# Gate arithmetic, setup steps and the way into DeltaNet put in another order in a two-layer diffusion backbone

**Trace summary.** The page is one execution under the profiler, slowest core; times in us unless marked ns, Lnnn a source line. Parts: engine busy times, 40 slices in busy tenths (PEclk is TensorE's granted clock), DMA queues, the critical chain, the costliest instruction groups (busy, mean ns, idle before and its releaser), DMA issues.

```text
span 3045.0 us, 42164 instructions
## 1 busy us (share of the span) xinstructions
PE 2771.4 (91%) x16424; PEld 2235.0 (73%) x16424; DVE 1008.1 (33%) x1758; ACT 1083.5 (36%) x1846; POOL 913.4 (30%) x418
## 2 busy tenths in 40 slices
PE   6899999767679679899999997999979998999999
PEld 4788888666665468688888885778756665768887
DVE  2655520374757500211111114221335663021111
ACT  3343331436366321421111224332445556152221
POOL 2122232343436362232323223222200004334443
PEclk8999999878789889899999998999989998999999
DMA  6344443203020141112122113343352220222222
GB/s 246 125 155 154 154 157 129 110 22 115 22 84 15 66 149 56 42 55 70 57 68 68 50 49 128 131 149 115 104 186 63 63 63 28 97 69 97 97 97 83
DMA packets 111033, 288.26 MB, mean 95 GB/s; under 512 B 9904, under 2 KB 41136, under 8 KB 104624
## 3 DMA queue, kind: packets, MB, share of 16 engines
q1 hardware_dynamic: 95920, 265.91, 25.9%
q10 hardware_dynamic: 14976, 20.45, 1.9%
HBM read 239.27 MB, written 47.05 MB: 94 GB/s over the span
## 4 chain that ended last, share of the span: by engine, by line
PE 82%; DVE 7%; ACT 4%; issue 3%; POOL 3%; DMA 1%; SPq 0%; POOLq 0%; DVEq 0%; ACTq 0%
PE ps L503 19%; PE ps L504 19%; PE ps L505 19%; PE ps L1169 3%; PE ps L1145 3%; PE ps L1157 2%; PE ps L1135 1%; PE ps L1074 1%; PE ps L880 1%; DVE ps L2189 1%; PE ps L577 1%; PE ps L593 1%; DVE Vall L2193 1%; PE ps L1045 1%; PE ps L1047 1%
## 5 line engine op out<-in xcount | busy, mean ns | idle before, releaser
L485 POOL TENSOR_TENSOR Wl<-raws,Wh 128x2048 fp32r<-128x2048 f32 (+3 forms) x140 | 599.8, 4285 | 1696.0 <-ACT Wh L479 1696.0
L503 PE MATMUL ps<-Hh,Wh 128*128 128x512 f32 x2144 | 763.4, 356 | 32.0 <-DVE Hl L2048 15.6
L504 PE MATMUL ps<-Hl,Wh 128*128 128x512 f32 x2144 | 756.0, 353 | 0.0
L505 PE MATMUL ps<-Hh,Wl 128*128 128x512 f32 x2144 | 750.6, 350 | 0.0
L503 PEld LDWEIGHTS ps<-Hh,Wh 128*128 128x128 f32 x2144 | 408.5, 191 | 113.1 <-issue 37.1
L505 PEld LDWEIGHTS ps<-Hh,Wl 128*128 128x128 f32 x2144 | 407.5, 190 | 57.1
L504 PEld LDWEIGHTS ps<-Hl,Wh 128*128 128x128 f32 x2144 | 409.0, 191 | 51.5
L479 ACT ACTIVATE Wh<-raws 128x2048 fp32r<-128x2048 f32 (+3 forms) x140 | 247.5, 1768 | 429.9 <-PE ps L505 398.5
L2397 DVE SCALAR_TENSOR_TENSOR xT<-ps,mod,xT 128x512 f32 x96 | 60.6, 659 | 493.2 <-PE ps L505 493.2
L2414 DVE TENSOR_TENSOR hdb<-sgb,ps 128x768 f32<-128x768 f32 (+1 forms) x44 | 36.1, 821 | 499.9 <-PE ps L505 499.9
L2134 DVE SCALAR_TENSOR_TENSOR ybuf<-ubuf,vec,ybuf 128x770 f32<-128x770 f32 x144 | 169.9, 1180 | 56.8 <-ACT ybuf L1327 42.4
(11 more groups left out here) (341 smaller groups left out, 4473.4 us busy)
## 6 DMA issues: line engine op xcount, KB each, us to landing
raws<-in_slabs SPq DMA_DIRECT2D x234, 512.0 KB, 4.5
ada<-in_ada SPq DMA_DIRECT2D x32, 1024.0 KB, 5.1
adb<-in_ada SPq DMA_DIRECT2D x16, 1024.0 KB, 5.5
chunks<-obuf ACTq DMA_DIRECT2D x52, 256.0 KB, 2.0
chunks<-obuf ACTq DMA_DIRECT2D x52, 128.0 KB, 1.9
chunks<-ebuf SPq DMA_DIRECT2D x17, 384.0 KB, 2.6
mst<-mix SPq DMA_DIRECT2D x16, 384.0 KB, 4.8
raws<-in_slabs SPq DMA_DIRECT2D x16, 384.0 KB, 3.8
```

The lines of the kernel that those rows point to most:

```text
L485: nc.gpsimd.tensor_tensor(Wl[n % 2][:, 0:w], raw[n % 2][:, 0:w], Wh[n % 2][:, 0:w].bitcast(f32), ALU.subtract).then_inc(sig("slab_lo"), 1)
L503: nc.tensor.matmul(o, lhs(c)[0], rhs(c, t0, t1)[0], start=(s == 0), stop=False)
L504: nc.tensor.matmul(o, lhs(c)[0], rhs(c, t0, t1)[1], start=False, stop=False)
L505: last = nc.tensor.matmul(o, lhs(c)[1], rhs(c, t0, t1)[0], start=False, stop=(s == k - 1))
```

**Starting point.**

- median of 3 runs: 3047.39 us
- the profiled execution's own time: 3046.74 us
- its span: 3045.0 us
- TensorE (PE) busy: 2771.4 us, 91%
- VectorE, ScalarE, GpSimd busy: 1008.1, 1083.5, 913.4 us
- mean granted TensorE clock: 0.947
- setup, 0 to 77 us: TensorE busy: 12.86 + 5.33 + 32.80 us
- 77 to 120 us: TensorE busy: 35.09 us
- 120 to 540 us: TensorE busy: 420.00 us
- 540 to 562, 562 to 600 us: TensorE busy: 19.66, 25.64 us

**Task.**

```python
p = h @ w_in                                   # h: modulated RMSNorm of x, (tokens, 1024)
u = centred_depthwise_conv_silu(p[..., :EV_CONV], conv_w, conv_b)
z = p[..., EV_CONV:EV_CONV + EV_GATE]
small = p[..., EV_CONV + EV_GATE:]
b_raw, a_raw, dt_raw = jnp.split(small, [2 * DN_HEADS, 4 * DN_HEADS], axis=-1)
beta = jax.nn.sigmoid(b_raw)
g = -jnp.exp(dn_a_log) * jax.nn.softplus(a_raw + dn_dt_bias)
dt = jax.nn.softplus(dt_raw + ssd_dt_bias)
a = dt * -jnp.exp(ssd_a_log)
# DeltaNet, by chunks of tokens, in both directions
gc = jnp.cumsum(gch, axis=-1)
decay = jnp.exp(jnp.where(causal, gc[..., :, None] - gc[..., None, :], -jnp.inf))
a = jnp.where(strict, jnp.einsum("bhid,bhjd->bhij", kb, kc) * decay, 0.0)
```

**Change tried.** TensorE's setup loop runs step b-3 in turn b instead of b-2. The first slab is loaded between the token blocks and its high part is made between the squares. VectorE's gate arithmetic is cut in three and put between the first convolutions; ScalarE's gate exponentials stand between the copies of chunks 0 and 1. The cumulating products stand between the two last input chunks, with VectorE's copies, ScalarE's exponentials, GpSimd's first copies and four masks ahead of the barrier. The DeltaNet k and q of the first half are loaded with slab 24. Buffers are laid out in another order so that these may be written early.

```diff
@@ pe_setup
-            for b in range(ADA_FIRST + 2):
+            for b in range(ADA_FIRST + 3):
                 if b < ADA_FIRST:
                     pe_ada_rows(pe, b % 2, b, 16 * (b // 2) + 16)
                 if 1 <= b <= ADA_FIRST:
                     if b == 1:
                         pe.wait_ge(sig("rstd_ln"), 1)
                     pe_ada_turn(pe, (b - 1) % 2, b - 1)
-                if b >= 2:
-                    step(b - 2)
+                if b >= 3:
+                    step(b - 3)
@@ pe_in0
             slab(0, 24)
-            slab(0, 25, False)
+            slab_ready(pe, 25, 0)
+            chunk(0, 25, 0)
+            pe.wait_ge(sig("gate_step"), 26)
+            pe.wait_ge(sig("ada_taken"), 34)
+            pe.wait_ge(sig("mod_evac"), 34)
+            flat = gcol[:, 0, :, :].rearrange("p c n -> p (c n)")
+            for b, mat in enumerate((tri[0], tri[1], ones)):
+                ins = nc.tensor.matmul(ps[:, 4 + b, 0:NT * 48], mat, flat, start=True, stop=True)
+            ins.then_inc(sig("cum_sums"), 1)
+            chunk(0, 25, 1)
@@ pe_deltanet
-            pe.wait_ge(sig("ld_dk"), 16 * g + 16)
...
+                if q == 0:
+                    pe.wait_ge(sig("ld_dk"), 16 * g + 16)
@@ tensor_program
-            phase_begin(pe, 1)
-            flat = gcol[:, 0, :, :].rearrange("p c n -> p (c n)")
-            for b, mat in enumerate((tri[0], tri[1], ones)):
-                ins = nc.tensor.matmul(ps[:, b, 0:NT * 48], mat, flat, start=True, stop=True)
-            ins.then_inc(sig("cum_sums"), 1)
-            pe.wait_ge(sig("cum_ready"), 6)
@@ act_sums
+                if weights and k == 4:
+                    weights()
@@ act_in0
                 copy_out(i, 0, 0)
-                copy_out(i, 0, 1)
                 if gates:
                     gates()
+                copy_out(i, 0, 1)
...
+                        if last and jj == 1 and cc == 1:
+                            act.wait_ge(sig("cum_ready"), 6)
+                            for j in (2, 3, 4):
+                                nc.scalar.activation(gcol[:, j, :, :], gcol[:, j, :, :], ACT.Exp).then_inc(sig("cum_exp"), 1)
@@ scalar_program
-            act_sums(act, 0, T, 0, ready=lambda k: act.wait_ge(sig(f"x_in{k // 2}"), 16))
-            hi_slab(act, 0, 0)
+            act_sums(act, 0, T, 0, ready=lambda k: act.wait_ge(sig(f"x_in{k // 2}"), 16), weights=lambda: hi_slab(act, 0, 0))
...
-            phase_begin(act, 1)
-            act.wait_ge(sig("cum_ready"), 6)
-            for j in (2, 3, 4):
-                nc.scalar.activation(gcol[:, j, :, :], gcol[:, j, :, :], ACT.Exp).then_inc(sig("cum_exp"), 1)
@@ pool_deltanet
+            if g:
+                phase_begin(pool, 2)
             pool.wait_ge(sig("cum_exp"), 3)
-            for e in (0, 1):
-                pool.wait_ge(sig(f"store{e}"), 32 * 27)
...
+            if not g:
+                phase_begin(pool, 1)
+                for e in (0, 1):
+                    pool.wait_ge(sig(f"store{e}"), 32 * 27)
@@ dve_in0
-            dve_conv(dve, 0, lambda r: block(0, r) if r >= 2 else None)
+            link = Link(dve, "gate_step")
+            dve_gate_sums(dve, link)
+            dve.wait_ge(sig("edges"), 6)
+            def first(r):
+                if r >= 2:
+                    block(0, r)
+                if r:
+                    (dve_gate_logs, dve_gate_steps, lambda *_: None)[r - 1](dve, link)
+            dve_conv(dve, 0, first)
@@ vector_program
-            dve_gates(dve)
-            dve.wait_ge(sig("edges"), 6)
             dve_in0(dve)
-            phase_end(dve, "dve")
-            phase_begin(dve, 1)
             dve.wait_ge(sig("cum_sums"), 1)
...
+            phase_end(dve, "dve")
@@ sync_program
             for k in range(0, KD, 2):
+                if k == 4:
+                    load_slab(sp, 0, 0)
                 sp.dma_start(xT[:, k:k + 2, :], a["xT"][k:k + 2].rearrange("k p t -> p k t")).then_inc(sig(f"x_in{k // 2}"), 16)
+            sp.dma_start(graw[:, :], a["gate_w"]).then_inc(sig("graw_in"), 16)
             load_ada(sp, 0)
-            load_slab(sp, 0, 0)
-            sp.dma_start(graw[:, :], a["gate_w"]).then_inc(sig("graw_in"), 16)
             load_ada(sp, 1)
...
+                if n == 24:
+                    for e in (0, 1):
+                        sp.wait_ge(sig(f"store{e}"), 32 * 19)
+                    for t, off, name in ((dk, 8, "ld_dk"), (dq, 0, "ld_dq")):
+                        sp.dma_start(t[:, :, :], scr_p[:, off:off + 4, :]).then_inc(sig(name), 16)
```

More of the change, by code:

```diff
@@ L325, in build @@
                 with ExitStack() as s3:
+                    obuf = [tile(s3, f"obuf{j}", [776]) for j in range(2)]
                     ubuf = [tile(s3, f"ubuf{j}", [776]) for j in range(2)]
                     ybuf = [tile(s3, f"ybuf{j}", [776]) for j in range(2)]
-                    obuf = [tile(s3, f"obuf{j}", [776]) for j in range(2)]
                     spw = [tile(s3, f"spw{j}", [NT, 48]) for j in range(6)]
@@ L358, in build @@
         with ExitStack() as st:
[L359 to L362, removed]
+            TTs = tile(st, "TTs", [NT, 2, 4, P])
+            vtok, ktok = tile(st, "vtok", [NT, 512]), tile(st, "ktok", [NT, 512])
+            ATs = tile(st, "ATs", [NT, 2, 4, P])
+            dv = tile(st, "dv", [4, T])
             Sall = tile(st, "Sall", [2, 4, P])
@@ L365, in build @@
             with ExitStack() as s2:
[L366 to L382, removed]
+                rr = [tile(s2, f"rr{d}", [4, P]) for d in range(2)]
@@ new lines, in build @@
+                vn = [tile(s2, f"vn{d}", [4, P]) for d in range(2)]
+                vs = [tile(s2, f"vs{d}", [4, P]) for d in range(2)]
+                to = [tile(s2, f"to{d}", [4, P]) for d in range(2)]
+            KE = tile(st, "KE", [NT, 4, P])
+            KEsys = tile(st, "KEsys", [BS, BS])
+            bpad, bsys = tile(st, "bpad", [2, BS]), tile(st, "bsys", [2, BS])
+            bsc = tile(st, "bsc", [2, BS])
+            ksm, krc, kcol, qcol = (tile(st, n, [BS]) for n in ("ksm", "krc", "kcol", "qcol"))
@@ new lines, in build @@
+            osum, orst = tile(st, "osum", [NT, 4]), tile(st, "orst", [NT, 4])
+            dq, dk = (tile(st, f"d{n}", [4, T]) for n in "qk")
+            dgg = {j: tile(st, f"dgg{j}", [2, NT, 4]) for j in (0, 2, 3, 4)}
+            with ExitStack() as s3:
+                rhs = [tile(s3, f"rhs{j}", [4, P]) for j in range(8)]
+            with ExitStack() as s3:
+                Vall = tile(s3, "Vall", [2, BS, BS])
+                Wall, WT0c = tile(s3, "Wall", [BS, BS]), tile(s3, "WT0c", [BS, BS])
@@ L383, in build @@
+            with ExitStack() as s3:
+                X5 = [tile(s3, f"X5{j}", [4, BS]) for j in range(NT)]
+                X6 = [tile(s3, f"X6{j}", [4, 64]) for j in range(2)]
+            with ExitStack() as s3:
+                zbuf = tile(s3, "zbuf", [4, T])
+                xjunk = tile(s3, "xjunk", [2, 4, P])
             KEc = Sall[:, :, :, :].rearrange("p d h n -> p (d h n)").rearrange("p (i s) -> p i s", s=BS)
@@ L389, in build @@
             R6 = dv[:, :, :].rearrange("p h t -> p (h t)")[:, 0:24 * 64].rearrange("p (s n) -> p s n", n=64)
[L390 to L394, removed]
         with ExitStack() as st:
@@ L1261, in pairbank, with act_sums @@
             return banks(2 * pair, 2, w)
-        def act_sums(act, r, w, wides, ready=None):
+        def act_sums(act, r, w, wides, ready=None, weights=None):
             for k in range(KD):
+                if weights and k == 4:
+                    weights()
                 if ready:
@@ L1972, in gpsimd_program @@
             pool.wait_ge(sig("lo_even"), 4)
+            pool.wait_ge(sig("lo_odd"), 4)
             for j in range(2):
@@ L1982, in gpsimd_program @@
             for g in range(2):
-                phase_begin(pool, 1 + g)
                 pool_deltanet(pool, g)
@@ L2088, in dve_mod_first, with dve_gate_sums @@
             dve.wait_ge(sig("amod_done"), b + 1)
-        def dve_gates(dve):
-            link = Link(dve, "gate_step")
+        def dve_gate_sums(dve, link):
             dve.wait_ge(sig("lam_sum"), 1)
@@ L2100, in dve_gates, with dve_gate_logs @@
                                                 -1.0, x[:, :, :].rearrange("p c n -> p (c n)"), ALU.mult, ALU.min))
+        def dve_gate_logs(dve, link):
+            f = [t[:, :, :].rearrange("p c n -> p (c n)") for t in spw]
             dve.wait_ge(sig("gate_exp"), 4)
-            f = [t[:, :, :].rearrange("p c n -> p (c n)") for t in spw]
             link(nc.vector.tensor_scalar(f[2], f[1], 2.0, None, ALU.add))
@@ L2113, in dve_gates, with dve_gate_steps @@
             link(nc.vector.scalar_tensor_tensor(f[5], f[4], 2.0, f[5], ALU.mult, ALU.add))
+        def dve_gate_steps(dve, link):
             link(nc.vector.tensor_copy(dts[:, :, :], spw[5][:, :, 16:48]))
@@ L2573, in sums @@
             def sums(b):
-                return ps[:, b, 0:NT * 48].rearrange("p (c n) -> p c n", n=48)
```

(6 more changed lines are left out.)

**Outcome.** The kernel now needs 1.1% less time.

The changed kernel takes 3012.30 us (median of 4 runs, 3010.99 to 3013.64) against 3047.87 us before on the same chip: ratio 0.9885, 95% interval 0.9868 to 0.9903. The profiled executions span 3011.9 and 3045.0 us, a difference of 33.1 us.

The account below looks back on a forecast made before the run. The prediction took TensorE, busy 91% of the span, as the bound, so only its waits could give a gain. Its terms, 10 + 9 + 6 = 25 us, less 1 for small new waits, gave 24 and 3023 us, between 3014 and 3033.

Parts of the forecast that it names:

- the sum: Whole kernel: 10 us in setup, 9 at the first input chunks and 6 into DeltaNet, together 25 us less.
- Setup: TensorE's setup loop: waits ahead of three even steps (8.4 us) close, slow matmuls spared (3 us), 1.5 us cost: 10 us less.
- The new load order and the early split of the first slab: Setup: first weight split amid ScalarE's squares, modulation block loads behind it: an estimated cost of 1.5 us.
- First slabs: First input chunks: waits of 4.6 and 3.1 us and slow matmuls behind them vanish: 9 us less.
- the clock term: First input chunks: slow matmuls behind the two waits on TensorE, some 1.5 us.
- The way into DeltaNet: Last input chunk to DeltaNet's products: of an 11.1 us gap about 5 us are left: 6 us less.
- a table load of 1.28 us: ScalarE ahead of the last gate chunk: counted within the about 5 us left of the gap before DeltaNet.
- The strongest way to the other side: Setup loads lag, table loads and cumulating products eat the end's gain, first chunks give 3 us: 3044 us; within 0.2%: chance 0.04.
- All three terms: Gains forecast in setup, at the first input chunks and into DeltaNet: 10, 9 and 6 us.

**Why the direction was right and the sum too small.**

The main cause: TensorE sets this kernel's time, and the change closes waits of TensorE in three places. Each place pays twice, with the idle time and with the matmuls behind it, which ran at a lower granted clock. From slab 1's to slab 2's modulation rows the granted clock was 0.83 before and is 1.00 after; from the last input chunk to DeltaNet's k and q it was 0.77 and is 1.00. That is 3.6 us in the first place for the same 117 instructions (21.99 us busy, then 18.40). In the second it is 2.5 us from DeltaNet's first product to its first product of k and q (18.26 us, then 15.73). The kernel before, with idle time merely filled by products that nobody reads, took 3041.98 us in place of 3047.62. The Trainium skill ("TensorE: Matmul & The Clock Gate", Part 1: The HAM clock gate) says that the array runs at 1.2 GHz when idle and at 2.4 GHz when busy; the trace agrees: four products of DeltaNet took 3.75 us behind 6.5 us of idling and 1.96 us behind 2.0 us.

The forecast was 3023 us, from 3014 to 3033; measured are 3012.3, below the range. The traces give 34.3 us up to the point where the touched code ends, against the 25 us of the sum, and 1.2 us are lost in untouched work behind it. Point by point:

- **Setup, 10 us forecast, 12.8 measured; the term was too small.** The mechanism was right: one more step and one more block of rows between a modulation turn and the step that needs it cover VectorE's latency. With that loop shift alone, without the rest of the change, the kernel took 3031.55 us, and its setup ended at 64.47 us in place of 77.20. I counted the waits ahead of three even steps (8.4 us), but step 0 waited as well, 4.20 us. The next block of rows and its turn now fill that wait. Two small waits stay, 1.16 and 0.53 us. All waits together went from 12.6 to 1.7 us, the start came 1.0 us later, and what is left of the 12.8 is matmuls at full clock: from the first modulation product to the transposes TensorE was busy 38.34 us before and 35.38 us after, 3.0 us less for the same 257 instructions. For those I had said 3, which was right in size. The extra load on the DMA queues made no new wait.
- **The new load order and the early split of the first slab, 1.5 us of cost forecast.** The cost was put too high. The squares' sum does end 1.0 us later, but GpSimd is then done earlier with the gate weights (28.7 us, not 32.4 as with the loop shift alone), a VectorE operation takes 0.16 us in place of 1.59, and step 0 no longer waits 1.19 us. Balance: the setup ended at 64.39 us with these two and at 64.47 without. Another execution with the changed setup code ended it at 63.21 us, so the term lies between nothing and a gain of 1.3 us.
- **First slabs, 9 us forecast, 11.3 measured; the clock term was too small.** The waits of 4.6 and 3.1 us were read rightly and are gone. For slow matmuls behind them I took 1.5 us; it is 3.6. With the gate arithmetic split alone the stretch took 18.43 us in place of 29.70 and the kernel 3034.25 us. The granted clock of 0.83 and the 21.99 us busy stand in the trace before, so the term could have been sized closer beforehand.
- **The way into DeltaNet, 6 us forecast, 10.2 measured; the step that failed most.** I had taken 5 us as left of the gap of 11.1 us. It went to 2.0 us, with 1.5 us of cumulating products elsewhere: 7.6 us gained. I had also put a table load of 1.28 us on the path. It isn't there: ScalarE loads the table at 529.25 us, right behind its exponentials, and waits for its next input until 534.46. The Trainium skill ("ScalarE: Activation LUTs", What ACT_TABLE_LOAD costs) gives about 1283 ns for such a load, which this trace has too; its place decides whether it costs anything. And I left out the clock altogether: DeltaNet's first four products took 3.75 us in place of 1.96, and the whole stretch to k and q 2.5 us more than now, although the line with the 3.75 stood in the timeline that I drew the gap from. With the cumulating products and all that hangs on them put back behind the barrier, the changed kernel took 3022.32 us, 10.0 us more. Its gap was 10.0 us and not 11.1: 0.9 us of the gap before were cumulating products that ran slower in that one execution.
- **The strongest way to the other side** was that loads of modulation weights could not keep up. They did keep up: from step 0 on TensorE never waits for them, while DMA moves 266 GB/s between 35 and 62.5 us.
- **The range was too narrow at the lower end.** All three terms fell short, so their errors added up. The clock behind waits is behind 2.1 us of it at the first slabs and 2.5 us on the way into DeltaNet, the uncounted wait of step 0 and the load order that cost nothing behind the setup's, the table load behind 1.3 us.

The medians differ by 35.6 us and the traces by 33.1; the ratio's interval, 30 to 40 us, holds both, and no part of this difference is explained further. The split of the 12.8 us into waits and clock is an account of two traces; the loop shift, the gate split and the part behind the last chunk were each measured by a run: 16.1, 13.4 and 10.0 us by the medians. Together these are 39.5 us against 35.6 for the whole change, and the first two have an interval of some 5 us to either side, so the shares are no finer than that.

**What to carry to other kernels.**

A wait of TensorE is worth its idle time and the slow matmuls behind it: take the granted clock and the busy time of the stretch, not only the list of waits, and compare a repeated instruction's time behind the wait with its usual one. When a step waits for a chain on other engines, put one more independent piece of TensorE's own work between the request and the use; one turn of lookahead ended the setup 12.7 us earlier here with a change of three lines. Count the first use too, where the pipeline fills, and before a table load is put on the path, look whether its engine waits for an input anyway.

**What the runs showed of the hardware.**

- Short idle times do not always cost the clock. Behind the same wait of 2.69 to 2.70 us in the setup the first matmul took 0.50 us in some cases and 0.79 or 0.80 in others, within one execution and between executions. Kernels with the same setup code ended it at 77.2, 78.0 and 79.1 us. Behind the barrier's wait of 1.99 us the first two cumulating products took 1.21 us in three kernels, 1.67 in the kernel before and 2.25 in the one with useless products in its waits. A term for the clock behind such waits is uncertain by a microsecond or so, an estimate from these spreads.
- Useless products can pay: 13 of 504 columns in three waits made the kernel before 5.6 us faster (ratio 0.9981, 0.9971 to 0.9990).
- A VectorE operation on 128x2 elements took 1.59 us beside GpSimd's split of the gate weights and ended when that did (32.43 and 32.42 us). With GpSimd done by 28.7 us the same operation took 0.16 us. The traces show this side by side; no run isolates it.
- ScalarE's table load ran 5 us ahead of the activation that needs it, while that activation's input was still being computed.
